# One bf16 copy of each FFN's weights, and three passes that gather their chunks with indirect DMAs on GpSimd

**Profiler page.** The page is one execution under the profiler, slowest core; times in us unless marked ns, Lnnn a source line. Parts: engine busy times, 40 slices in busy tenths (PEclk is TensorE's granted clock), DMA queues, the critical chain, the costliest instruction groups (busy, mean ns, idle before and its releaser), DMA issues.

```text
span 2884.8 us, 41662 instructions; the slowest of 8 cores (2847.2 to 2884.8 us)
## 1 busy us (share of the span) xinstructions
PE 2609.6 (90%) x12120; PEld 1155.7 (40%) x12120; DVE 1549.5 (54%) x2468; ACT 1442.0 (50%) x2412; POOL 157.5 (5%) x243
## 2 busy tenths in 40 slices
PE   5799999999999999989998989889889897887897
PEld 2344444444444444434444434334334343343343
DVE  2235556554655655545555745756754657366352
ACT  2134554636364544445454774755753646546611
POOL 1110000000000000000000000000000000000000
PEclk9999999999999999999999999999999998898998
DMA  8999767797977889898989778467566573373443
GB/s 174 184 203 229 201 173 196 181 207 193 214 187 196 191 197 197 190 211 214 214 231 205 208 170 214 151 166 198 169 166 219 163 221 108 101 245 104 126 154 110
DMA packets 210618, 532.40 MB, mean 185 GB/s; under 512 B 29728, under 2 KB 48288, under 8 KB 207456
## 3 DMA queue, kind: packets, MB, share of 16 engines
q1 hardware_dynamic: 155952, 417.23, 47.8%
q0 software_dynamic: 54448, 112.51, 25.2%
HBM read 549.88 MB, written 127.66 MB: 235 GB/s over the span
## 4 chain that ended last, share of the span: by engine, by line
PE 64%; DMA 14%; ACT 8%; DVE 6%; issue 6%; SPq 0%; ACTq 0%; DVEq 0%; POOL 0%; POOLq 0%
PE ps L447 19%; PE ps L415 17%; PE ps L423 16%; DMA s_ring<-bgu 7%; PE ps L400 7%; DMA s_ring<-wgu 2%; PE ps L463 2%; DVE s_sg L794 1%; ACT L682 1%; DMA s_ring<-wd 1%; DMA bgu<-s_ring 1%; DVE s_hseq L885 1%; PE ps L433 1%; ACT s_sqn L629 1%; ACT s_a_t L677 1%
## 5 line engine op out<-in xcount | busy, mean ns | idle before, releaser
L415 PE MATMUL ps<-s_hnf,s_ring 128*128 128x512 bf16 x3168 | 776.8, 388 | 69.7 <-DMA s_ring<-bgu 39.8
L423 PE MATMUL ps<-s_hnf,s_ring 128*128 128x512 bf16 x3168 | 754.3, 381 | 0.0
L447 PE MATMUL ps<-s_act,s_ring 128*128 128x512 bf16 x3168 | 720.7, 384 | 33.7 <-DVE s_act L800 21.6
L794 DVE SCALAR_TENSOR_TENSOR s_sg<-s_sg,ps 128x512 f32<-128x512 f32 x396 | 271.7, 686 | 699.0 <-ACT s_sg L586 698.7
L586 ACT ACTIVATE s_sg<-ps 128x512 f32<-128x512 f32 x396 | 235.7, 596 | 602.2 <-PE ps L415 600.5
L415 PEld LDWEIGHTS ps<-s_hnf,s_ring 128*128 128x128 bf16 x3168 | 307.8, 99 | 473.8 <-issue 140.9
L447 PEld LDWEIGHTS ps<-s_act,s_ring 128*128 128x128 bf16 x3168 | 308.6, 99 | 420.5 <-issue 67.0
L423 PEld LDWEIGHTS ps<-s_hnf,s_ring 128*128 128x128 bf16 x3168 | 311.9, 98 | 379.8 <-issue 11.7
L800 DVE TENSOR_TENSOR s_act<-ps,s_sg 128x512 bf16<-128x512 f32 x396 | 273.8, 691 | 98.2 <-PE ps L423 79.0
L400 PE MATMUL ps<-s_hnm,s_ring 128*128 128x512 bf16 x832 | 197.7, 383 | 10.5 <-DVE s_hnm L848 6.8
L594 ACT ACTIVATE s_y<-ps 128x512 f32<-128x512 f32 x144 | 85.2, 591 | 236.2 <-PE ps L447 234.1
(11 more groups left out here) (124 smaller groups left out, 1990.5 us busy)
## 6 DMA issues: line engine op xcount, KB each, us to landing
s_ring<-bgu SPq DMA_DIRECT2D x297, 512.0 KB, 6.4
s_ring<-bd SPq DMA_DIRECT2D x216, 352.0 KB, 4.1
s_ring<-bwin SPq DMA_DIRECT2D x114, 256.0 KB, 4.2
s_X<-xs SPq DMA_DIRECT2D x104, 256.0 KB, 4.8
s_ring<-bguB SPq DMA_DIRECT2D x44, 512.0 KB, 4.9
s_ring<-wgu POOLq DMA_DIRECT2D x33, 512.0 KB, 12.9
z_save<-s_X SPq DMA_DIRECT2D x32, 512.0 KB, 10.1
bgu<-s_ring SPq DMA_DIRECT2D x22, 512.0 KB, 7.6
```

Of the source, the lines that this page charges most:

```text
L415: ins = pe.matmul(bg[:], lhsT=w[:, kk * 256:kk * 256 + 128], rhs=hnf[s % 2][:, kk, :], start=(kk == 0), stop=(kk == 7))
L423: ins = pe.matmul(bu[:], lhsT=w[:, kk * 256 + 128:kk * 256 + 256], rhs=hnf[s % 2][:, kk, :], start=(kk == 0), stop=(kk == 7))
L447: ins = pe.matmul(ps[m % 4][:], lhsT=w[:, kk % HJ * 128:(kk % HJ + 1) * 128], rhs=act[:, kk, :], start=(kk == 0), stop=(kk == NJ - 1))
L794: ve.scalar_tensor_tensor(out=sg[j % 2][:], in0=sg[j % 2][:], scalar=1.0, in1=ps[2 * (j % 2)][:], op0=ALU.add, op1=ALU.mult).then_inc(*S[" ...
```

**Timings so far.**

| | us |
|---|---|
| median of 3 runs | 2900.45 |
| the 3 runs | 2871.06, 2956.52, 2900.45 |
| profiled execution, span of the slowest core (core 5) | 2884.8 |
| profiled execution, spans of the 8 cores | 2847.2 to 2884.8 |
| PE (TensorE) busy in that span | 2609.6 (90%) |
| DVE, ACT, POOL busy | 1549.5, 1442.0, 157.5 |

**Reference program.**

```python
x = x + 0.5 * rms_norm(swiglu(rms_norm(x, g1), w_gu1, w_down1), p1)      # FFN 1, inner width 2816
y = hybrid_mixer(rms_norm(x, gm), w_in, conv, gates, sinks, w_o)         # RG-LRU scan || attention, window 128
x = x + rms_norm(y, pm)
x = x + 0.5 * rms_norm(swiglu(rms_norm(x, g2), w_gu2, w_down2), p2)      # FFN 2, inner width 2816

def swiglu(x, w_gu, w_down):
    gate, up = jnp.split(x @ w_gu, 2, axis=-1)
    return (jax.nn.silu(gate) * up) @ w_down
```

**Modification.** One scratch copy per FFN, picked by the core.

The inputs and copies of sets A and B are gone, and with them 76 of the 132 cast copies. The 56 that are left stand 6 to a pass (slots 0, 4, 8, 21, 25, 29) in passes 2 to 11. The scratch of FFN 1 and FFN 2 lies together, one tensor of 256 rows for each chunk: rows 0 to 127 are FFN 1, rows 128 to 255 FFN 2. In passes 13 to 15 POOL loads the 114 FFN chunks (3 times 22 and 16) into the ring with indirect DMAs, whose row numbers, one for each partition, stand in two new columns of the table. POOL therefore takes part in the order at every use of a chunk whose successor by 5 is such a load. SyncE still loads the mixer's chunks of these passes and all chunks of the others.

```diff
+def is_picked(use):
+
+    return use[1][-1] in "AB"
...
     chunks = [("w_in", "win", n, 0, 1024) for n in range(4, 14)] + [("w_o", "wo", n, 0, 1024) for n in range(8)]
-    for st in "AB2":
-        chunks += [("w_" + st, "wgu" + st, j, 0, 2048) for j in range(NJ)]
-        chunks += [("w_" + st, "wd" + st, m, h * HJ * 128, HJ * 128) for m in range(8) for h in range(2)]
+    chunks += [("w_2", "wgu2", j, 0, 2048) for j in range(NJ)]
+    chunks += [("w_2", "wd2", m, h * HJ * 128, HJ * 128) for m in range(8) for h in range(2)]
     plan = {(0, 4 + 4 * n): [("w_lru", "win", n, 0, 1024)] for n in range(4)}
-    slots = (0, 2, 4, 6, 8, 10, 21, 23, 25, 27, 29)
+    slots = (0, 4, 8, 21, 25, 29)
     for n, chunk in enumerate(chunks):
-        plan.setdefault((2 + n // 11, slots[n % 11]), []).append(chunk)
+        plan.setdefault((2 + n // 6, slots[n % 6]), []).append(chunk)
...
+    bgu = [scratch("bgu%d" % j, [2 * 128, 2048], BF16) for j in range(NJ)]
+    bd = [[scratch("bd%d_%d" % (m, h), [2 * 128, HJ * 128], BF16) for h in range(2)] for m in range(8)]
...
+            def picked_load(u):
+
+                key, name, index, col, cols = weights[u]
+                col_t = 2 * NMIX + "AB".index(name[-1])
+                po.wait_ge(*used(weights[u - NSLOT][0]))
+                kept = use_of[(key[0], index % 2) + key[2:]]
+                po.wait_ge(*S["back%d" % (kept % NSLOT)][weights[kept][0]])
+                last = [c for where in sorted(casts) for c in casts[where] if c[0] == "w_2"][-1]
+                po.wait_ge(*S["w_2"][last[1:]])
+                both = bgu[index] if name[:3] == "wgu" else bd[index][col // (HJ * 128)]
+                po.indirect_dma_start(out=ring[u % NSLOT][:, 0:cols], out_offset=None, in_=both[:, :],
+                                      in_offset=bass.IndirectOffsetOnAxis(ap=table[:, col_t:col_t + 1], axis=0)
+                                      ).then_inc(*S["ringc%d" % (u % NSLOT)](*key))
+
             def position(key):
                 u = use_of[key] + NSLOT
                 if u < len(weights) and is_cast(weights[u]):
                     cast_load(u)
+                elif u < len(weights) and is_picked(weights[u]):
+                    picked_load(u)
...
             def position(*keys):
                 for key in keys:
                     u = use_of[key]
                     store_back(u + 2)
-                    if u + NSLOT < len(weights) and not is_cast(weights[u + NSLOT]):
+                    if u + NSLOT < len(weights) and not by_pool(u + NSLOT):
                         load(u + NSLOT)
...
-    table = np.zeros((128, 2 * NMIX), np.uint32)
+    table = np.zeros((128, 2 * NMIX + 2), np.uint32)
+    table[:, 2 * NMIX], table[:, 2 * NMIX + 1] = ffn["A"] * 128 + p, ffn["B"] * 128 + p
```

More of the change, by code:

```diff
@@ L258, in emit @@
     given, made = {}, {}
-    for st in "1AB2":
+    for st in "12":
         given["wgu" + st] = dt_in("wgu" + st, [NJ, 128, 2048])
         given["wd" + st] = dt_in("wd" + st, [8, 128, 2816])
-        made["wgu" + st] = scratch("bgu" + st, [NJ, 128, 2048], BF16)
-        made["wd" + st] = scratch("bd" + st, [8, 128, 2816], BF16)
+    bgu = [scratch("bgu%d" % j, [2 * 128, 2048], BF16) for j in range(NJ)]
+    bd = [[scratch("bd%d_%d" % (m, h), [2 * 128, HJ * 128], BF16) for h in range(2)] for m in range(8)]
     given["win"], given["wo"] = dt_in("win", [14, 128, 1024]), dt_in("wo", [8, 128, 1024])
@@ L269, in emit @@
     ident_d = dt_in("ident", [128, 128])
-    table_d = dt_in("table", [128, 2 * NMIX], U32)
+    table_d = dt_in("table", [128, 2 * NMIX + 2], U32)
     out = nc.dram_tensor("out", [NMIX, 128, 8 * NT], F32, kind="ExternalOutput").ap()
@@ L333, in emit @@
         ones = sb("ones", [128, 128], BF16)
-        table = sb("table", [128, 2 * NMIX], U32)
+        table = sb("table", [128, 2 * NMIX + 2], U32)
         ps = [stack.enter_context(nc.psum_tensor("ps%d" % i, [128, NT], F32)) for i in range(8)]
@@ L359, in width, with by_pool, bf16_copy @@
             return 4 if kind in ("ln", "la") else 8
+        def by_pool(u):
+            return is_cast(weights[u]) or is_picked(weights[u])
         def loaded(key):
             u = use_of[key]
-            return S[("ringc%d" if is_cast(weights[u]) else "ring%d") % (u % NSLOT)][key]
+            return S[("ringc%d" if by_pool(u) else "ring%d") % (u % NSLOT)][key]
+        def bf16_copy(name, index, col, cols):
+            if name[:2] == "wi" or name == "wo":
+                return made[name][index][:, col:col + cols]
+            rows = slice(128 * (name[-1] == "2"), 128 * (name[-1] == "2") + 128)
+            return bgu[index][rows, :] if name[:3] == "wgu" else bd[index][col // (HJ * 128)][rows, :]
         def used(key):
@@ L995, in chunk @@
                     po.wait_ge(*(S["gate"][s, n] if n < NJ else S["dhalf"][s, n - NJ]))
-                    po.dma_start(out=made[name][index][:, col:col + cols], in_=given[name][index][:, col:col + cols],
+                    po.dma_start(out=bf16_copy(name, index, col, cols), in_=given[name][index][:, col:col + cols],
                                  max_dma_last_dim=4096).then_inc(*S[group](name, index, col, cols))
@@ L1009, in lp, with gp, q, k_ @@
                 position(("lp", t, c))
+            def gp(i, c):
+                position(("gp", i, c))
+            def q(i, c):
+                position(("q", i, c))
+            def k_(i):
+                position(("k", i))
+            def v(i):
+                position(("v", i))
+            def op(i, m):
+                position(("op", i, m))
             def sources(i):
@@ L1071, in gpsimd @@
             po.wait_ge(*S["c_tab"]["table"])
-            does = {"gu": gu, "down": down, "lp": lp, "hg": hg, "hl": hl, "zg": zg, "xcopy": xcopy}
+            does = {"gu": gu, "down": down, "lp": lp, "gp": gp, "q": q, "k": k_, "v": v, "op": op, "hg": hg, "hl": hl, "zg": zg,
+                    "xcopy": xcopy}
             for p in order:
@@ L1086, in store_back @@
                     sp.wait_ge(*S["ringc%d" % (u % NSLOT)][key])
-                    sp.dma_start(out=made[name][index][:, col:col + cols],
+                    sp.dma_start(out=bf16_copy(name, index, col, cols),
                                  in_=ring[u % NSLOT][:, 0:cols]).then_inc(*S["back%d" % (u % NSLOT)](*key))
@@ L1103, in load @@
                 sp.dma_start(out=ring[u % NSLOT][:, 0:cols],
-                             in_=made[name][index][:, col:col + cols]).then_inc(*S["ring%d" % (u % NSLOT)](*key))
+                             in_=bf16_copy(name, index, col, cols)).then_inc(*S["ring%d" % (u % NSLOT)](*key))
             def position(*keys):
```

4 lines of the change are left out of this document (1 added, 3 removed).

**Effect.** Faster: a run takes 1.2% less time than it did.

The changed kernel takes 2844.93 us, median of 5 runs (2839.48 to 2954.99). The kernel before, with 5 runs by now, has a median of 2876.37 (2871.06 to 2956.52). One run of each is far above the others, with the cores of one die slower, and the comparison leaves them out: the ratio is 0.9882, 95% interval 0.9866 to 0.9899, so 1.2% faster. By the 2% that was set as the bound this is no change; by the interval it is a gain. In a second comparison, on another occasion, the same kernel came out at 0.9858 (0.9837 to 0.9880): between comparisons the ratio moves by some 0.2%, or 7 us.

What follows compares the result with a forecast made beforehand. Bound by TensorE, with a thin layer of DMA saturation from the casts' float32 reads. Core 3: 2876.1 - 29 - 4 + 6 = 2849, 36 us less; between 2850 and 2864 it said 2857, own range 2830 to 2875.

Steps and rivals of the forecast that it cites:

- the forecast's own range: Whole kernel: 2830 to 2875 us for the prediction's own case, chance 0.62, as runs scatter.
- rival C: All passes: every ring wait goes, TensorE at pass 3's speed, gathers free; core 3 2832, core 5 2830 us; chance 0.10.
- Ring waits, 80% of them gone: Waits ahead of pass 14, where casts run: 38 us saved on core 5, 29 on core 3.
- Slower matmuls around the waits: Passes 4 to 10: TensorE busy time falls 5 us on core 5, 4 on core 3; bounds 0 and 8.
- DMA saturation: Passes 4 and 6: float32 cast reads fill the DMA engines, 362 GB/s with waits against 294 without; 254 after.
- Picked loads hidden, landing in 6 us: Passes 13 to 15: the ring hides the 114 POOL loads, adding 0 us; bounds 0 and 43.
- the curve: Passes 13 to 15, cost by load latency: 0 at 6 us, 1.5 at 8, 7 at 10, 43 at 12.4.
- The queue behind the gathers: Four places in passes 13 to 15: picked loads wait behind big gathers in POOL's queue, +6 us; bounds 0 and 26.
- a price of 8: Passes 13 to 15: by the skill's queue rule, picked loads get nothing until the gather's share is done: 8 us, not 6.
- Rival A: Passes 8 to 12: waits come from stores and gathers, only a third goes; core 5 at 2875 us; chance 0.15.
- Rival B: Passes 13 to 15: picked loads take 12.4 to 14.2 us, +43 to +80, span 2886 to 2923; chance 0.13.

Runs made afterwards that it cites:

- plain loads: Changed kernel with FFN 1's chunks loaded by plain SyncE DMAs on all cores in passes 13 to 15, no choice of FFN: ratio 0.9870 to the kernel before.
- the mixed order: Kernel before, with the gate and up casts and the down casts of each set in turns: ratio 0.9988 to the kernel before.
- the delayed kernel: Changed kernel with each picked load issued one use of a chunk later, three slots' time instead of four: ratio 0.9946 to the kernel before.

**Why the prediction was right, and where it missed.**

The time lies in the forecast's own range: 2857 was said, 2844.93 measured. The sum was 36 us off a span of 2884.8, ratio 0.9875; 0.9882 is the result. That the two ratios agree so well is luck in part. In the profiles the slowest span fell by 47 us, to 2837.9, where the sum had 2849; core 3 lies 11 us under its sum and core 5, at 2828.1, 20 under, both nearer to rival C. But 2884.8 came from an execution above the middle of the kernel before, whose five runs have a median of 2876, and 2837.9 from the fastest one of the changed kernel. Two terms were too small and one too large.

*Ring waits, 80% of them gone (38 us on core 5, 29 on core 3).* Measured in passes 4 to 13: core 5 from 44.8 to 3.1, core 3 from 33.0 to 4.7, so 42 and 28. Passes 4 to 10 lost all their waits, also beside the stores; that I had left a fifth there was too careful. On core 3 the term came out right by two errors against each other: I took 80% of 36.3, of which 3.3 lay behind the casts, and 86% of the rest went. Core 3 did end last in the profile, but by 0.7 us over core 4, and in other executions it is core 1 or 7: which core is last changes from one to the next.

*Slower matmuls around the waits (5 and 4 us, bounds 0 and 8).* TensorE's busy time in passes 4 to 10 fell by 7 us on core 5 and by 11 on core 3, from 910 to 899. This term was mis-sized: I had read it off core 5 and put core 3, which sets the sum, at less, and there it was larger than my upper bound.

*DMA saturation.* I had set pass 6 beside pass 4 by two stretches, 74% against 101%. The stretch of pass 6 begins when four of its six casts are out. Over all six the share is 93%, at 203 GB/s, and TensorE is still never idle; over the same slots of pass 4 it is 100% at 195 GB/s, with 36.15 of 40 us of matmuls:

```profile
579.00:619.00 40.00, 36.15 (x165) 15.81 (x166) 24.42 (x36) 13.15 (x21) 3.27 (x6) 1.00 1.00 195
851.00:891.00 40.00, 40.00 (x186) 18.18 (x186) 25.80 (x38) 13.88 (x23) 4.63 (x7) 1.00 0.93 203
```

So pass 6 stood much nearer the edge than the prediction said. What tells the two apart is again how long a ring load takes over the slots of gate and up work: a median of 12.3 us in pass 4 and 4.5 in pass 6, longest 20.1 and 9.3, with a room of 13.8.

*Picked loads hidden, landing in 6 us (0).* They land in 5.2 us in the median for gate and up chunks and 3.8 for down halves, and cost nothing against plain loads, as far as 0.3% can tell. But the curve that I gave with it, 1.5 us at a latency of 8 and the knee near 10, is wrong in its use: it takes one latency for all loads. Taking one slot away, 2.4 to 3.5 us, cost 18 us and not 2, as loads in stretches full of stores take up to 7.7 us already and those behind a gather 11. The margin was thinner than the prediction said.

*The queue behind the gathers (+6).* This step failed in its reason. The places were right: chunk 18 of pass 13 waits 1.8 us, chunk 9 of pass 15 waits 2.5 after POOL's hold, on core 3. But passes 13 to 15 together took 1.0 us more on core 3 and 2.9 less on core 5, not 6 more. I had reckoned that a load in SyncE's queue shares the engines with the gather, while one in POOL's has to stand behind it. The runs show that in either queue a load issued some 4 us after `zg` lands with it or just behind it (0.7 us behind in the kernel before, 0.4 with plain loads, 1.7 for a picked one). So the kernel before paid for the gathers as well, and it waited for mixer chunks there (2.4 us on core 3 in pass 15, 2.1 on core 5 in pass 14), which I had not taken off. The Trainium skill's rule ("DMA: Bandwidth & Descriptors", "Queues, rings and completion order") has queues take turns on an engine and one ring consumed in order. The landing of the picked load behind its gather agrees with it; that taking turns brings a load of the other queue in earlier, as I had drawn from it, no run here shows, nor a price of 8.

Rival A (waits come from stores and gathers) falls as it was put: pass 9 has its stores still and is clean. But the account of the waits left something out. The 294 GB/s that pass 6 bears is no bound for pass 9, whose casts before were down casts too, from slot 2 on, and which waited 7.1 us on core 5 with the stores on top. Stores and casts seem to add up, as in the mixed order. Rival B (slow gathers) falls at the measured latency, but it stood nearer than its 12 us. Rival C (all waits gone, and more) was right for passes 4 to 10, on both cores; what kept core 3 from it are the 5 to 10 us of waits left in passes 11 to 16.

**What to carry to other kernels.**

Look for the stretch in which the prefetches land late, not at the mean share of the DMA engines over the span (73% here before), nor at a full stretch alone, and add up all that runs there: ring loads, casts with their float32 reads, stores, gathers. The copies that could not be dropped cost nothing here once they were spread. A prefetch has as much room as the slowest load of the stretch leaves, so a margin is tested by taking one slot away. A large gather in front of prefetches delays them from its own queue and from another, and cutting it into pieces of the prefetches' own size took the waits away.

**What the runs showed that I had not expected.**

A gather by row numbers of 512 KB lands 1 us later than a plain load of the same passes, 5.2 us against 4.2 in the median, of which 0.6 is its longer issue (0.94 us on POOL, 0.33 on SyncE); the issue took 1.40 us all through the stores' stretch of pass 14 in the delayed kernel. A plain load issued 4 us after a 2 MB gather of another queue took 10 to 13 us and landed just behind it. The same DMA engines carried 231 GB/s of bf16 copies, loads and stores over a pass without one wait, and made TensorE wait at 196 with casts among them, where the figure counts what a cast writes and not its float32 read. And one slot of prefetch was worth 18 us: taking it from the picked loads raised the ring waits of passes 13 to 15 from 3 to 6 us up to 21, taking it from plain loads from 6 to 14.
